# A new order of loads, key blocks and scan steps in a conditioned attention and linear-attention layer

**Trace summary.** The page is one execution under the profiler, slowest core; times in us unless marked ns, Lnnn a source line. Parts: engine busy times, 40 slices in busy tenths (PEclk is TensorE's granted clock), DMA queues, the critical chain, the costliest instruction groups (busy, mean ns, idle before and its releaser), DMA issues.

```text
span 365.7 us, 5224 instructions; the slowest of 8 cores (355.5 to 365.7 us)
## 1 busy us (share of the span) xinstructions
PE 313.8 (86%) x2022; PEld 265.2 (73%) x2022; DVE 220.6 (60%) x463; ACT 170.5 (47%) x315; POOL 27.6 (8%) x29
## 2 busy tenths in 40 slices
PE   4039995989986979999699989899996979999992
PEld 3039995945753757667699878788995969999791
DVE  1687784563465678456157577628775661755845
ACT  2336318674374652546342846525624244643512
POOL 0000000000000000000000111100000000268121
PEclk9998999999998999999969999999998799999998
DMA  7999749985451480000424280067056869654303
GB/s 188 304 346 343 257 94 289 339 299 186 146 172 60 135 323 3 0 3 0 178 111 153 79 344 2 0 232 228 3 143 262 234 232 335 235 227 125 110 0 115
DMA packets 17276, 62.48 MB, mean 171 GB/s; under 512 B 1970, under 2 KB 2148, under 8 KB 16996
## 3 DMA queue, kind: packets, MB, share of 16 engines
q1 hardware_dynamic: 16692, 60.58, 48.8%
q10 hardware_dynamic: 560, 1.57, 1.4%
HBM read 61.10 MB, written 1.05 MB: 170 GB/s over the span
## 4 chain that ended last, share of the span: by engine, by line
PE 50%; DVE 17%; DMA 13%; ACT 12%; issue 3%; POOL 2%; SPq 1%; DVEq 0%; ACTq 0%; POOLq 0%
PE bank L550 11%; PE bank L551 11%; PE bank L552 11%; PE bank L658 10%; DMA w_raw<-in_w_panels 6%; DMA ada_scale<-in_ada_t 5%; DVE w_lo L1155 5%; ACT tmp L1494 2%; ACT w_hi L1517 2%; DMA xr_raw<-in_x_rows 2%; PE bank L587 1%; DVE xt_lo L1020 1%; DVE ada_scale L976 1%; DMA gate_b_tile<-in_ada_t 1%; POOL m_lo L529 1%
## 5 line engine op out<-in xcount | busy, mean ns | idle before, releaser
L1155 DVE TENSOR_TENSOR w_lo<-w_raw,w_hi 128x1024 fp32r<-128x1024 f32 x52 | 62.3, 1221 | 38.9 <-ACT w_hi L1517 38.5
L550 PE MATMUL bank<-h_hi,w_hi 128*128 128x256 f32 (+1 forms) x192 | 58.8, 306 | 6.1 <-DVE w_lo L1155 4.4
L1517 ACT ACTIVATE w_hi<-w_raw 128x1024 fp32r<-128x1024 f32 x52 | 53.3, 1052 | 21.8 <-DMA w_raw<-in_w_panels 21.7
L551 PE MATMUL bank<-h_lo,w_hi 128*128 128x256 f32 (+1 forms) x192 | 56.7, 296 | 0.0
L552 PE MATMUL bank<-h_hi,w_lo 128*128 128x256 f32 (+1 forms) x192 | 56.6, 295 | 0.0
L550 PE MATMUL bank<-wkz_hi,xt_hi 128*128 128x272 f32 x96 | 31.2, 325 | 18.4 <-DVE xt_lo L1020 18.3
L550 PEld LDWEIGHTS bank<-h_hi,w_hi 128*128 128x128 f32 x192 | 38.7, 202 | 7.7 <-DVE w_lo L1155 5.2
L551 PEld LDWEIGHTS bank<-h_lo,w_hi 128*128 128x128 f32 x192 | 38.8, 202 | 0.3 <-issue 0.2
L552 PEld LDWEIGHTS bank<-h_hi,w_lo 128*128 128x128 f32 x192 | 38.6, 201 | 0.0
L550 PEld LDWEIGHTS bank<-wkz_hi,xt_hi 128*128 128x128 f32 x96 | 20.2, 210 | 20.1 <-DVE xt_lo L1020 16.1
L658 PE MATMUL bank<-xr_raw,kd 128*128 128x512 f32 x64 | 28.7, 593 | 2.1 <-DVE kd L1126 2.1
(11 more groups left out here) (250 smaller groups left out, 678.1 us busy)
## 6 DMA issues: line engine op xcount, KB each, us to landing
w_raw<-in_w_panels SPq DMA_DIRECT2D x52, 512.0 KB, 6.1
xt_raw<-in_x_cols SPq DMA_DIRECT2D x12, 512.0 KB, 12.2
xr_raw<-in_x_rows SPq DMA_DIRECT2D x12, 512.0 KB, 6.1
ada_shift<-in_ada_t SPq DMA_DIRECT2D x3, 1024.0 KB, 13.4
ada_scale<-in_ada_t SPq DMA_DIRECT2D x2, 1024.0 KB, 13.8
xt_raw_more<-in_x_cols SPq DMA_DIRECT2D x4, 512.0 KB, 7.0
gate_a_tile<-in_ada_t SPq DMA_DIRECT2D x4, 512.0 KB, 5.3
gate_b_tile<-in_ada_t SPq DMA_DIRECT2D x4, 512.0 KB, 6.3
```

The costliest lines, as they stand in the source:

```text
L550: mm(o, a_hi, b_hi, start=start, stop=False)
L551: mm(o, a_hi, b_lo, start=False, stop=False)
L1155: V.tensor_tensor(w_lo[:, r], w_raw[:, r], w_hi[:, r].bitcast(F32), ALU.subtract).then_inc(w_ready, 1)
L1517: A(w_hi[:, q % RING], w_raw[:, q % RING], ACT.Copy).then_inc(w_hi_ready, 1)
```

**Starting point.**

| | before |
|---|---|
| median of 3 runs | 369.06 us (368.62 to 370.67) |
| the profiled execution's own time | 367.54 us |
| its span on the slowest core | 365.7 us (cores: 355.5 to 365.7) |
| TensorE matmul busy | 313.8 us (86%) |
| VectorE busy | 220.6 us (60%) |
| ScalarE busy | 170.5 us (47%) |
| GpSimd busy | 27.6 us (8%) |
| mean transfer rate | 171 GB/s, 62.48 MB |

**Reference program.**

```python
mod = silu(c) @ ada_w + ada_b
shift, scale, gate = split(mod, 3)
h = rms_norm(x, g_norm) * (1 + scale) + shift          # (2048, 1024)
qa, ka, va, ga, qb, kb, vb, gb, za, zm = split(h @ w_in)
ya = window_attention(qa, ka, va, sinks) * silu(ga)
log_alpha = log_sigmoid(za @ w_alpha + b_alpha) / 16
# chunks of 64 tokens: S = diag(prod alpha) S + sum (k * later alphas) v^T; o = q S
yb = rms_norm(linear_attention(qb, kb, vb, log_alpha), g_head) * silu(gb)
merged = sigmoid(zm_a) * (ya @ w_br_a) + sigmoid(zm_b) * (yb @ w_br_b)
out = rms_norm(x + gate * (merged @ w_out), final_g)
```

**Patch.** The queue asks for the column tiles (`cols`) of ten blocks, in places four of which are now spare, ahead of any row block (`rows`); the third and fourth column tile stand behind the scale's tiles, and the shift's tiles between the later ones. The first two key blocks are computed together, row chunk by row chunk of the weights, and their raw keys are read out by ScalarE before VectorE finishes them. The squares of the first two column tiles are added by VectorE ahead of one short product each. Each scan step holds the key blocks six ahead of its outer products, with the first projections in the last three steps. The outer product's operands change sides, so that its sum is 1024 by 256 and is read out scaled, without transposes. The gate's eight tiles are loaded in two transfers and multiplied in the scan, in place of single ones among the later weights, and the kept copies of the condition go. The merge's and the scan result's additions and low parts move from GpSimd to VectorE.

```diff
 PREFIX = BLOCKS - TB
 OWN = PAIRS - 1
-XT_RING, XR_RING = 4, 8
-XR_MORE = 2
+XT_RING, XT_MORE, XR_RING, XR_MORE, KZ_RING = 6, 2, 8, 2, 4
...
 ORDER += [("br", n) for n in range(16)]
 ORDER += [("out", n) for n in range(len(PIECES))]
-SQUARE_ORDER = [4, 5, *range(PREFIX, BLOCKS), *range(KEY_LEAD, PREFIX)]
-RMS_FIRST = 4
-RMS_ORDER = [2, OWN, *range(KEY_LEAD // 2, OWN)]
+FIRST_KEYS = 2
+BY_COLUMN, BY_TREE = 4, 2
+EARLY_SPLITS = range(4)
+LATE_SPLITS = range(4, RING)
+RMS_ORDER = [2, 3, OWN, 4, 5, 6]
+SQUARE_ORDER = [2 * p + i for p in RMS_ORDER for i in range(2)]
...
-                k, n = ADA_TILES[i][0], len(ADA_TILES[i])
+            def ada(dst, group, tiles, loaded, i):
+                k, n = tiles[i][0], len(tiles[i])
                 sp.dma_start(dst[:, k:k + n, :], ada_t[8 * group + k:8 * group + k + n].rearrange("j p d -> p j d")
                              ).then_inc(loaded[i], 16)
+            def scale(i):
+                ada(ada_scale, 1, SCALE_TILES, scale_loaded, i)
+            def shift_part(i):
+                ada(ada_shift, 0, SHIFT_TILES, shift_loaded, i)
+            def gate(i):
+                if i == 0:
+                    sp.wait_ge(scale_summed, KB)
+                else:
+                    sp.wait_ge(gate_summed, KB // 2)
+                sp.dma_start(ada_gate[:], ada_t[16 + 4 * i:20 + 4 * i].rearrange("j p d -> p j d")).then_inc(gate_loaded[i], 16)
             def cols(s):
-                if s == XT_RING - 1:
+                if XT_RING - XT_MORE <= s < XT_RING:
                     sp.wait_ge(scale_summed, KB)
                 elif s >= XT_RING:
                     sp.wait_ge(acc_full, s - XT_RING + 1)
                 sp.dma_start(cols_raw_of(s), x_cols[s]).then_inc(xt_loaded[s % XT_RING], 16)
             def rows(s):
-                if s in (4, 5):
-                    sp.wait_ge(cols_summed, RMS_FIRST)
-                elif s == XR_RING - XR_MORE:
+                if XR_RING - XR_MORE - BY_COLUMN <= s < XR_RING - XR_MORE:
+                    sp.wait_ge(cols_summed, BY_COLUMN)
+                elif XR_RING - XR_MORE <= s < XR_RING:
                     sp.wait_ge(shift_summed, KB)
                 elif XR_RING <= s < PREFIX:
                     sp.wait_ge(g_done, s - XR_RING + 1)
...
             def quarter(q):
                 if q < RING:
                     sp.wait_ge(shift_summed, KB)
-                    if q == 3:
+                    if ROWS_MORE_SLOT <= q < ROWS_MORE_SLOT + XR_MORE:
                         sp.wait_ge(g_done, XR_RING)
-                    if q == RING - 1:
-                        sp.wait_ge(c_late_ready, 1)
                 else:
                     sp.wait_ge(*used_up(q - RING))
                 sp.dma_start(w_raw[:, q % RING, :, :], w_in[q]).then_inc(w_loaded[q % RING], 16)
-            def gate(j):
-                if j == 0:
-                    sp.wait_ge(g_done, PREFIX)
-                elif j == 1:
-                    sp.wait_ge(acc_full, BLOCKS)
-                else:
-                    sp.wait_ge(gate_summed, j - 1)
-                sp.dma_start(gate_tile[j % 2][:], ada_t[16 + j]).then_inc(gate_loaded[j % 2], 16)
...
             sp.dma_start(tables[:, :TABLES_FIRST], tables_in[:, :TABLES_FIRST]).then_inc(first_loaded, 16)
-            ada(ada_scale, 1, scale_loaded, 1)
+            scale(1)
             sp.dma_start(wkz_raw[:], wkz_in).then_inc(wkz_loaded, 16)
-            ada(ada_scale, 1, scale_loaded, 2)
             cols(0)
-            ada(ada_scale, 1, scale_loaded, 3)
-            ada(ada_scale, 1, scale_loaded, 4)
+            scale(2)
             cols(1)
-            ada(ada_shift, 0, shift_loaded, 0)
+            scale(3)
+            scale(4)
             cols(2)
+            cols(3)
             sp.dma_start(sink8, sinks.partition_broadcast(P)).then_inc(consts_loaded, 16)
             for at, n in zip(LOW_RANK_AT, (RANK + 1, RANK, RANK + 1)):
-                sp.dma_start(w_al_raw[at:at + n, :], w_alpha[0:n, :]).then_inc(consts_loaded, 16)
+                sp.dma_start(w_al_raw[at:at + n, :], w_alpha[0:n, :]).then_inc(low_rank_loaded, 16)
+            cols(4)
+            shift_part(0)
+            cols(5)
+            shift_part(1)
+            cols(6)
+            shift_part(2)
+            cols(7)
+            shift_part(3)
+            cols(8)
             sp.dma_start(tables[:, TABLES_FIRST:], tables_in[:, TABLES_FIRST:]).then_inc(consts_loaded, 16)
-            ada(ada_shift, 0, shift_loaded, 1)
-            cols(3)
-            ada(ada_shift, 0, shift_loaded, 2)
-            ada(ada_shift, 0, shift_loaded, 3)
-            ada(ada_shift, 0, shift_loaded, 4)
-            cols(4)
-            cols(5)
-            rows(4)
-            rows(5)
-            cols(6)
-            rows(0)
-            cols(7)
-            rows(1)
-            for s in (*range(PREFIX, BLOCKS), 2, 3, 6, 7):
+            shift_part(4)
+            cols(9)
+            for s in (0, 1, 4, 5):
                 rows(s)
-            cols(8)
-            cols(9)
-            sp.wait_ge(xr_squared, 2 + TB)
+            cols(10)
+            rows(2)
+            rows(3)
+            cols(11)
+            for s in (6, 7, *range(PREFIX, BLOCKS)):
+                rows(s)
+            sp.wait_ge(xr_squared, SQUARE_ORDER.index(BLOCKS - 1) + 1)
             sp.dma_start(h_raw[:], x_own).then_inc(xo_loaded, 16)
+            gate(0)
+            cols(12)
+            cols(13)
             rows(8)
             rows(9)
-            for p in range(3, OWN):
-                for s in (2 * p + 4, 2 * p + 5):
-                    if s < BLOCKS:
-                        cols(s)
-                    if s < PREFIX:
-                        rows(s)
-                for q in range(*{3: (0, 0), 4: (0, 0), 5: (0, 3), 6: (3, 6)}[p]):
-                    quarter(q)
+            cols(14)
+            rows(10)
+            gate(1)
+            cols(15)
+            rows(11)
+            for q in range(4):
+                quarter(q)
...
+            def key_terms(s, k):
+                cols = slice(k * P, (k + 1) * P)
+                return three(key_bank(s)[:, :KZ], cols_high_of(s)[:, cols], cols_low_of(s)[:, cols], wkz_hi[:, k, :], wkz_lo[:, k, :],
+                             k == 0, k == KB - 1)
+            def keys_first():
+                for k in range(KB):
+                    pe.wait_ge(wkz_ready, k + 1)
+                    for s in range(FIRST_KEYS):
+                        if k == 0:
+                            pe.wait_ge(xt_ready, s + 1)
+                        last = key_terms(s, k)
+                        if k == KB - 1:
+                            last.then_inc(acc_full, 1)
...
-            def column_sums(s):
+            def column_sums():
+                for s in range(BY_TREE):
+                    pe.wait_ge(cols_added, s + 1)
+                    mm(c_acc[:, s:s + 1], square_room(s)[:, 0:P], ones[:, 0:1], start=True, stop=True).then_inc(cols_summed, 1)
+            def column_sum(s):
                 pe.wait_ge(cols_squared, s + 1)
                 for k in range(KB):
-                    last = mm(c_acc[:, s:s + 1], xr_raw[:, 4 + s % 2, k * P:(k + 1) * P], ones[:, 0:1], start=k == 0, stop=k == KB - 1)
+                    last = mm(c_acc[:, s:s + 1], square_room(s)[:, k * P:(k + 1) * P], ones[:, 0:1], start=k == 0, stop=k == KB - 1)
                 last.then_inc(cols_summed, 1)
...
-                        b = slice(half * 512, (half + 1) * 512)
-                        o = g_acc[2 * hp + half][:]
-                        last = mm(o, kd_of(p)[:, i, a], rows_of(s)[:, b], start=s == 0, stop=s == PREFIX - 1)
+                for k in range(KB):
+                    last = mm(g_part(k), rows_of(s)[:, k * P:(k + 1) * P], kd_of(p)[:, i, :], start=s == 0, stop=s == PREFIX - 1,
+                              skip_group_check=True)
                 last.then_inc(g_done, 1)
...
                 mm(ps_x[:, 0:256], ones[:], ksum[:], start=True, stop=True).then_inc(ksum_full, 1)
-            def g_transpose(t):
-                pe.wait_ge(g_read, 4)
-                if t < 2:
-                    pe.wait_ge(decay_ready, 1)
-                else:
-                    pe.wait_ge(gt_plain_ready, t - 1)
-                for dd in range(2):
-                    for hp in range(2):
-                        k = 2 * t + dd
-                        last = nc.tensor.transpose(ps_t[t % 2][:, dd * 256 + hp * P:dd * 256 + (hp + 1) * P],
-                                                   g_rows[:, hp, k * P:(k + 1) * P], ident)
-                last.then_inc(gt_full, 1)
...
             def scan_step(p, first, second):
+                if p == 3:
+                    rms_rows()
+                if p > 2:
+                    decay_sums(p - 1)
+                za_transpose(p)
                 first()
-                za_transpose(p - 1)
-                outer(2 * p - 4)
-                decay_logits(p - 1)
+                decay_logits(p)
+                outer(2 * p - 2)
```

(295 more changed lines are left out.)

390 lines of the change are left out of this document (135 added, 255 removed).

**Effect.** New time over old: 1.0614, so slower.

The kernel with the change takes 391.35 us (391.21 to 398.51, 4 runs) where the kernel before takes 368.84 us: a ratio of 1.0614, 95% interval 1.0534 to 1.0694. It is slower by 6%; 352 us were predicted. All ratios go by undisturbed runs alone, of which an experiment has two to seven; the microseconds beside them are medians of all runs, and of the undisturbed ones in the last two experiments.

The account below looks back on a forecast made before the run. TensorE was taken as limiting, losing time to late scan tiles, a queue blocked by gate tiles and small work. Gains less 4 us for VectorE waits came to about 17 us off 369: 352 us, 342 to 364 in 8 cases of 10.

Parts of the forecast that it names:

- ten column tiles ahead of any row block: Scan, 50 to 70 us and similar gaps after: ten key blocks through before the scan's products start, 5 to 9 us gained.
- the gate's products in the scan: Eight gate products of 1.24 us on VectorE move into the scan, 10 us in about two steps; 4 us charged for waits.
- VectorE's fixed order: Strongest rival: VectorE falls behind in the scan, steps stall TensorE some 5 us, clock falls, 375 us; slower by over 0.5%: 0.08.
- 17 us faster: The sum of the prediction's terms, about 17 us off 369.
- the transposes of the scan's result: The scan's result comes out transposed already, so four transposes of 0.59 us go: 2.4 us gained.
- the gate tiles in the weight queue: From 280 to 305 us: gate tiles, one with a 4.62 us transfer on the chain, leave the weight queue; 4 to 7 us gained.
- The wait behind the eighth weight quarter: That quarter waits for the condition's kept copy, then 5.28 us for its transfer, TensorE idle behind it; 3 to 4 us go.
- the two short column sums: Two of four column sums of 1.68 us become one short product each: 3 us gained.

**Why the prediction was wrong.**

**The main cause.** The kernel went from 368.84 to 391.35 us, and most of these 22.5 us were lost because the new order of requests put the urgent tiles of the scan behind a wait that they do not need. All these transfers are requested by one queue, in a fixed order. After eight row blocks and the own rows' blocks it now waits for the squares of the own rows, from 63.2 to 97.7 us, and then asks for the own tokens' input (1.25 MB) and half of the gate (2 MB) before the next column tiles; ScalarE, which splits those tiles, sat idle 15.2 us until 114.2, and everything behind it in its order sat with it. The second half of the gate did the same to the last column tile, 9.9 us of ScalarE until 142.2. Moving those transfers behind the tiles, with nothing else touched, took the ratio to the kernel before from 1.0614 to 1.0118. A wait for the own rows' squares was in the old order too, and cost the queue 14.2 us there; in that trace ScalarE waited for no column tile behind it.

**The step that failed.** The prediction said that the new order asks for ten column tiles ahead of any row block, "so ten key blocks can be through before the scan's products start", and took 5 to 9 us from that and from the gaps after it. The first half came true: with the change nine key blocks were done at 64.7 us, against six done and the seventh begun before. But the sum looked at what the order brings first and not at what it makes wait next; for the queue's wait it had no term. Once the twelfth column tile and the row blocks behind it were asked for, the queue stood still for 34.5 us, and the lead was spent (in each scan step the keys stand eight blocks, not six, ahead of the outer products, where the old order had four): the scan's last product came 29.4 us later than before (220.6 against 191.2 us) instead of some 10 us earlier, which is what the prediction's terms for the scan add up to. That the wait would be long could in part be read from the diff, whose new `SQUARE_ORDER` puts the squares of blocks 4 to 7 ahead of the own rows', where the old one had only blocks 4 and 5. The trace shows the rest: on ScalarE the own rows' squares also stand behind the weights of the second pair, for which it waits 9.4 us until 90.4, while TensorE waits for and computes the first outer product. They run from 95.3 to 97.7 us.

The lead was not free either. The scan's products start at 82.6 us with the change and at 72.5 before, since more key blocks stand ahead of them, and TensorE then waits 6.5 us for the finished keys of blocks 4 and 5. The queue's long wait has no part in that: with the transfers moved behind the tiles they start at 82.8 us.

**The charge for VectorE.** The prediction charged 4 us for the gate's products in the scan and named VectorE's fixed order as the strongest way to a slower kernel, at 375 us. That effect is there but is the smaller one, and larger than 4 us: with the products cut to 8 of their 1024 columns, and the order of requests left as changed, the kernel took 381.65 us, 9.7 us less. On top of the better order the same cut took the ratio from 1.0118 to 0.9966, which is some 5.6 us. Each group of four products takes some 4.6 us of VectorE. With the change both groups stand on the chain of waits: the first through the second gate transfer, which waits for it, and the second ahead of the low-rank input for TensorE.

**What stays when both are undone.** Of the 29.4 us by which the scan ends later, moving the transfers took back 19.9 (220.6 to 200.7 us) and cutting the products on top of that 4.7 (to 196.0); 4.8 us are left. With the requests in the better order and the products cut, the kernel was level with the one before (0.9966, 0.9909 to 1.0023) and not 17 us faster. TensorE's busy time up to the end of the scan is then 154.3 us, against 155.2 before: there was idle time to win and little work. Its idle time there is 41.7 us against 36.0. The gap from 110 to 130 us went (none, against 3.4), but up to 30 us it idles 23.4 instead of 20.3 (22.8 with the products whole), from 130 to 150 it idles 4.3 instead of 1.6, and from 70 to 90 it idles 7.0 instead of 1.5, most of that ahead of the first outer product. That product waits for the keys of blocks 4 and 5, whose rows ScalarE now squares behind the first pair's decay. With the products whole and these squares moved up, the wait fell from 6.5 to 3.0 us and the scan ended 3.2 us earlier. Why the start is 3 us later was not tried; in the trace VectorE ends the low part of the second column tile at 27.8 us and the last piece of the key weights at 33.2, where before that came at 28.9. Nor did any run move the gate out of the scan: even with its products cut, the chain of waits there runs from the queue's wait, until 97.0 us, over the two gate transfers (14.3 and 16.7 us) to the own rows' scaling behind them, so what the transfers themselves cost stays open.

**What was right.** The second part, from the end of the scan to the end of the kernel, got 5.8 us shorter, where the prediction had 2.4 us for the transposes of the scan's result and 4 to 7 us for the gate tiles in the weight queue; no run separates the two, nor the merge's work that moved to VectorE. Before, TensorE idled 4.5 us at a granted clock of 0.86 from 280 to 305 us. As far behind the end of the scan, from 309.4 to 334.4 us, it does not idle with the change, at a granted clock of 1.00. The wait behind the eighth weight quarter is gone (TensorE's longest wait for a weight's low part is 1.4 us, and was 3.6), and the two short column sums are there (0.34 us for both, against 1.68 each). All of it together was less than what the one wait cost.

**What to carry to other kernels.**

Where one queue requests everything in a fixed order, read an order as a list of waits: for each wait, ask when it will end and which urgent tiles stand behind it, and put a wait that ends late, and any large transfer that nobody needs soon, behind all tiles that could already go. An early lead in one kind of tile is worth only what the next tile lets it keep. Work for a fixed-order engine is best priced where it stands: here 4.6 us of products on VectorE also held back the transfer that waited for them.

**What the runs showed of the hardware.**

A wait of TensorE was paid a second time by its clock. With the change TensorE waited 6.5 us ahead of the first outer product, and the 16 records of that product then took 6.44 us, where those of later ones take 3.46. The granted clock was 0.50, the lower of its two levels, from 82.6 to 88 us and 1.00 from 89 to 96. One record of an outer product takes 379 ns as a rule and 766 at most (PE line: min/median/max in ns):

```profile
L649 PE MATMUL bank<-kd,xr x128: 377/379/766, 82.6 to 218.8; 128*128 128x256 f32 x128
```

The length of the wait alone does not set this price: with the transfers moved behind the tiles the same product took 5.14 us after a wait of 6.5, and with the squares of two row blocks moved up as well 5.29 us after a wait of 3.0. The Trainium skill, "TensorE: Matmul & The Clock Gate", Part 1, says that the default state is throttled and that activity releases the throttle, with two rates, 1.2 and 2.4 GHz; the two durations, at 2.02 to 1, agree. The 7.6 us of longer busy time that came with the 21.8 us of added idle time in the scan fit this, but no run separates the clock's part of them.
